# A PEER layer's gathers: expert dots of two units moved to TensorE, repeated experts left out

**Profiler page.** How to read it: one execution, slowest core, us unless ns; L and a number is a source line. 1 busy time by engine, 2 the same in 40 slices (tenths; PEclk the granted TensorE clock), 3 DMA queues, 4 the chain that set the end, 5 groups by cost and what they waited for, 6 DMA issues and landing times.

```text
span 757.3 us, 5144 instructions; the slowest of 8 cores (752.3 to 757.3 us)
## 1 busy us (share of the span) xinstructions
PE 421.7 (56%) x2060; PEld 135.7 (18%) x2060; DVE 268.9 (36%) x418; ACT 77.8 (10%) x194; POOL 156.3 (21%) x135
## 2 busy tenths in 40 slices
PE   4799998887666666794604660036610076300664
PEld 0122332332111221452301110001100011000111
DVE  0500696221000000267578007781057600377002
ACT  0000012541000010020212000120001100010100
POOL 0000000000000000033587232323222233275100
PEclk9899999999999999898656996559975599855898
DMA  8999999999999999999999999999999999999992
GB/s 249 340 346 345 339 335 337 343 341 340 334 344 346 348 338 332 340 345 344 331 338 340 343 341 329 338 338 340 346 340 328 338 346 341 341 334 341 333 344 78
DMA packets 35213, 250.54 MB, mean 331 GB/s; under 512 B 4050, under 2 KB 4306, under 8 KB 4854
## 3 DMA queue, kind: packets, MB, share of 16 engines
q0 software_dynamic: 18432, 134.23, 51.8%
q1 hardware_dynamic: 16758, 115.99, 45.0%
HBM read 249.68 MB, written 0.52 MB: 330 GB/s over the span
## 4 chain that ended last, share of the span: by engine, by line
DMA 77%; PE 8%; DVE 7%; POOL 4%; issue 1%; SPq 1%; ACT 0%; DVEq 0%; POOLq 0%
DMA ring<-weights 35%; DMA ring<-exp_v,expert 26%; DMA ring<-exp_u,expert 16%; POOL ring L315 4%; PE z L344 2%; DVE prod L879 2%; DVE uc L880 2%; PE sc L614 2%; PE z L394 1%; DVE ring L1049 1%; PE z L397 1%; PE yps L364 1%; PE misc L364 0%; PE sc L367 0%; PE tr L421 0%
## 5 line engine op out<-in xcount | busy, mean ns | idle before, releaser
L614 PE MATMUL sc<-ring,spread 128*64 128x512 f32 x512 | 132.4, 646 | 239.6 <-DMA ring<-exp_v,expert 211.0
L1049 DVE SCALAR_TENSOR_TENSOR ring<-ring,x 128x2048 f32<-128x2048 f32 x64 | 146.8, 2294 | 185.3 <-DMA ring<-exp_u,expert 185.3
L315 POOL DMA_INDIRECT ring<-exp_u,expert x64 | 68.0, 1062 | 332.7 <-DVE expert L1034 211.8
L315 POOL DMA_INDIRECT ring<-exp_v,expert x64 | 86.8, 1356 | 101.2 <-DVE ring L1049 74.4
L344 PE MATMUL z<-ring,xT 128*64 128x512 f32 x384 | 90.6, 602 | 21.6 <-DMA ring<-weights 21.6
L614 PEld LDWEIGHTS sc<-ring,spread 128*64 128x64 f32 x512 | 33.5, 145 | 338.7 <-DMA ring<-exp_v,expert 295.8
L344 PE MATMUL z<-ring,x1T 128*64 128x256 f32 x256 | 36.0, 443 | 13.4 <-DMA ring<-weights 12.0
L344 PE MATMUL z<-ring,mT 128*64 128x512 f32 x128 | 31.0, 604 | 17.8 <-DMA ring<-weights 17.1
L344 PEld LDWEIGHTS z<-ring,xT 128*64 128x64 f32 x384 | 24.4, 136 | 73.8 <-DMA ring<-weights 37.2
L748 ACT ACTIVATE hid_g<-hid 128x8 f32<-128x8 f32 x8 | 1.7, 208 | 299.1 <-DVE ring L1049 299.1
L364 PE MATMUL yps<-ring,xT 128*64 128x512 f32 x64 | 19.1, 676 | 14.6 <-DMA ring<-weights 14.6
(11 more groups left out here) (209 smaller groups left out, 286.3 us busy)
## 6 DMA issues: line engine op xcount, KB each, us to landing
ring<-weights SPq DMA_DIRECT2D x108, 1024.0 KB, 33.7
xT<-x_t SPq DMA_DIRECT2D x1, 1152.0 KB, 10.7
ring<-exp_u,expert POOLq DMA_INDIRECT x64, 40.9
ring<-exp_v,expert POOLq DMA_INDIRECT x64, 40.3
out<-y SPq DMA_DIRECT2D x2, 256.0 KB, 2.1
xT<-x_t SPq DMA_DIRECT2D x1, 384.0 KB, 3.9
par<-params SPq DMA_DIRECT2D x1, 272.0 KB, 13.8
row_sel<-row_sel SPq DMA_DIRECT2D x1, 108.0 KB
```

What stands on the lines that cost most here:

```text
L315: pool.indirect_dma_start(ring[n % RING][:, :], None, table, bass.IndirectOffsetOnAxis(ap=expert[:, unit, k:k + 1], axis=0)).then_inc(gath ...
L614: m = pe.matmul(sc[T * e:T * e + T, b, :], spread[:, unit, k, :], w[:, c:c + B], start=False, stop=last)
L1049: dve.scalar_tensor_tensor(out=row, in0=row, scalar=1.0, in1=x2[:].rearrange("p c f -> p (c f)"), op0=ALU.mult, op1=ALU.mult, accum_out=hi ...
```

**Timings so far.**

| what | value |
|---|---|
| device time, median (range) of 3 | 757.97 us (757.78 to 758.9) |
| the profiled execution, slowest core | 757.3 us; cores 752.3 to 757.3 us |
| busy: PE, DVE, POOL, ACT | 421.7, 268.9, 156.3, 77.8 us |
| moved in all | 250.54 MB, mean 331 GB/s |
| of it by the gathers (queue q0) | 134.23 MB |
| chain that ended last: waits for DMA | 77% of the span |

**Computes.**

```python
D_MODEL, SEQ, PEER_HEADS, N_KEYS, D_KEY, TOPK = 2048, 512, 8, 128, 256, 16

def _peer_chunk(xc, w_peer_q, sub_keys_1, sub_keys_2, expert_u, expert_v):
    C = xc.shape[0]
    q = (xc @ w_peer_q).reshape(C, PEER_HEADS, 2, HALF_KEY)
    s1 = jnp.einsum('chd,nd->chn', q[:, :, 0], sub_keys_1)
    s2 = jnp.einsum('chd,nd->chn', q[:, :, 1], sub_keys_2)
    v1, i1 = lax.top_k(s1, TOPK)
    v2, i2 = lax.top_k(s2, TOPK)
    cand = (v1[..., :, None] + v2[..., None, :]).reshape(C, PEER_HEADS, TOPK * TOPK)
    cidx = (i1[..., :, None] * N_KEYS + i2[..., None, :]).reshape(C, PEER_HEADS, TOPK * TOPK)
    best, pos = lax.top_k(cand, TOPK)
    eidx = jnp.take_along_axis(cidx, pos, axis=-1).reshape(C, PEER_HEADS * TOPK)
    g = jax.nn.softmax(best, axis=-1).reshape(C, PEER_HEADS * TOPK)
    u = expert_u[eidx]                       # rows of 2048 float32
    h = jnp.einsum('cd,ced->ce', xc, u)
    a = jax.nn.gelu(h, approximate=False) * g
    return jnp.einsum('ce,ced->cd', a, expert_v[eidx])
```

**Change tried.** The gathered tiles come in another order: the u tiles of units 0 and 1 first (from the 21st on in turn with those of unit 2), then u of unit 3 in turn with v of unit 2, then v of units 3, 0 and 1. For each gathered row of units 0 and 1 (the owners), the dot is taken with all 64 tokens: TensorE turns the tile by 16 transposes, ScalarE copies them out of PSUM, TensorE multiplies with `x1T`. VectorE's dots remain for units 2 and 3.

Each expert of units 0 and 1 writes its slot number into a 128 x 128 table (first by second half of its index; one-hot matmuls). Units 1 to 3 look their experts up in it. One that a single slot owns, and that the same token has not chosen elsewhere, gets an index out of range, so that neither its u row nor its v row is gathered; its gate is scattered to the owner's cell in a 1 MB array in HBM, zeroed before. That array is read back before the v tiles of units 0 and 1, whose gate tiles are then full rather than diagonal.

```diff
--- before.py
+++ after.py
 ...
+def _tiles():
+    u = [[("u", unit, k) for k in range(TOPK)] for unit in range(UNITS)]
+    v = [[("v", unit, k) for k in range(TOPK)] for unit in range(UNITS)]
+    lead = 4
+    seq = u[0] + u[1][:lead]
+    for k in range(TOPK - lead):
+        seq += [u[2][k], u[1][lead + k]]
+    seq += u[2][TOPK - lead:]
+    for k in range(TOPK):
+        seq += [u[3][k], v[2][k]]
+    return seq + v[3] + v[0] + v[1]
+TILES = _tiles()
+PLACE = {tile: N_W + i for i, tile in enumerate(TILES)}
+DENSE_U = [t for t in TILES if t[0] == "u" and t[1] < OWNERS]
+SPARSE_U = [t for t in TILES if t[0] == "u" and t[1] >= OWNERS]
+ALL_V = [t for t in TILES if t[0] == "v"]
 ...
             m = n - RING
             if m < N_W:
                 return w_used, m + 1
-            unit, r = divmod(m - N_W, 2 * TOPK)
-            return (u_used, TOPK * unit + r + 1) if r < TOPK else (v_used, TOPK * unit + r - TOPK + 1)
+            tile = TILES[m - N_W]
+            if tile in DENSE_U:
+                return bank_turned, 4 * DENSE_U.index(tile) + 4
+            if tile in SPARSE_U:
+                return u_used, SPARSE_U.index(tile) + 1
+            return v_used, ALL_V.index(tile) + 1
 ...
             sp.dma_start(rows[:, :], rows_in).then_inc(con_landed, 16)
             sp.dma_start(row_sel[:, :], row_sel_in).then_inc(con_landed, 16)
-            for n in range(2, N_W):
+            for n in range(2, N_GB):
                 load(n)
+            sp.wait_ge(fill_ready, 1)
+            sp.dma_start(gates.rearrange("(p a c) o -> p a (c o)", p=P, c=B),
+                         zeros[:, :].unsqueeze(1).to_broadcast([P, N_CELL // P // B, B])).then_inc(fill_stored, 16)
+            for n in range(N_GB, N_W):
+                load(n)
+            sp.wait_ge(handed, (UNITS - 1) * TOPK * 16)
+            sp.wait_ge(look_read, (UNITS - 1) * TOPK // 2)
+            sp.dma_start(spread[:, 0:OWNERS, :, :].rearrange("p u k t -> p (u k t)"),
+                         gates.rearrange("(p c) o -> p (c o)", p=P)).then_inc(gates_landed, 16)
             for b in range(2):
 ...
+            def gather(tile):
+                kind, unit, k = tile
+                n = PLACE[tile]
+                if k == 0 and kind == "u":
+                    pool.wait_ge(expert_ready, unit + 1)
+                pool.wait_ge(*freed(n))
+                pool.indirect_dma_start(
+                    ring[n % RING][:, :], None, exp_u if kind == "u" else exp_v,
+                    bass.IndirectOffsetOnAxis(ap=expert[:, unit, k:k + 1], axis=0),
+                    bounds_check=N_EXP - 1, oob_is_err=False).then_inc(gathered[n % RING], 16)
+            def hand(unit, k):
+                if k == 0:
+                    pool.wait_ge(cell_ready, unit)
+                pool.indirect_dma_start(
+                    gates, bass.IndirectOffsetOnAxis(ap=cell[:, unit, k:k + 1], axis=0),
+                    share[:, unit, k:k + 1], None,
+                    bounds_check=N_CELL - 1, oob_is_err=False).then_inc(handed, 16)
+            for tile in TILES[0:TOPK]:
+                gather(tile)
+            pool.wait_ge(fill_stored, 16)
+            for i, tile in enumerate(TILES[TOPK:]):
+                gather(tile)
+                if i < (UNITS - 1) * TOPK:
+                    hand(1 + i // TOPK, i % TOPK)
 ...
+            def claim_experts(unit):
+                pe.wait_ge(first_ready, unit + 1)
+                pe.wait_ge(claims_ready, unit + 1)
+                for k in range(TOPK):
+                    m = pe.matmul(sc[:, 0, 0:NKEY], hot_a[:, k, :], claims[:, k, :], start=k == 0,
+                                  stop=k == TOPK - 1)
+                m.then_inc(claimed, 1)
+            def turn_first(unit, group):
+                if group == 0:
+                    pe.wait_ge(first_ready, unit + 1)
+                if unit > 1 or group:
+                    pe.wait_ge(first_t_ready, 4 * (unit - 1) + group)
+                for q in range(4):
+                    m = pe.transpose(sc[:, 1, P * q:P * q + P], hot_a[:, 4 * group + q, :], ident)
+                m.then_inc(first_turned, 1)
+            def look_up(unit, pair):
+                n = TOPK // 2 * (unit - 1) + pair
+                if pair == 0:
+                    pe.wait_ge(table_ready, min(unit, OWNERS))
+                    pe.wait_ge(swap_read, unit)
+                else:
+                    pe.wait_ge(look_read, n)
+                if pair % 2 == 0:
+                    pe.wait_ge(first_t_ready, 4 * (unit - 1) + pair // 2 + 1)
+                for q in range(2):
+                    m = pe.matmul(sc[:, 0, 2 * P + P * q:2 * P + P * q + P], hot_at[:, 2 * pair + q, :], table[:, :],
+                                  start=True, stop=True)
+                m.then_inc(looked, 1)
+            def swap_heads(unit):
+                pe.wait_ge(eid_ready, unit + 1)
+                pe.wait_ge(table_ready, min(unit, OWNERS))
+                if unit > 1:
+                    pe.wait_ge(look_read, TOPK // 2 * (unit - 1))
+                c = NKEY + TOPK * (unit - 1)
+                pe.matmul(sc[:, 0, c:c + TOPK], swap[:, :], eid[:, unit, :], start=True, stop=True).then_inc(swapped, 1)
+            unit_queries(1)
+            unit_turn(1)
+            unit_scores(1)
+            claim_experts(0)
+            unit_queries(2)
+            unit_turn(2)
+            unit_scores(2)
+            swap_heads(1)
+            for group in range(4):
+                turn_first(1, group)
+            for pair in range(TOPK // 2):
+                look_up(1, pair)
+            unit_queries(3)
+            claim_experts(1)
+            unit_turn(3)
+            unit_scores(3)
             for v in (V_LN2G, V_LN2B):
 ...
+            def turn_expert_rows(i):
+                w = slot(n_u(*DENSE_U[i][1:]))
+                for j in range(4):
+                    if i == 0:
+                        if j < 2:
+                            pe.wait_ge(rq_t_ready, UNITS)
+                        else:
+                            pe.wait_ge(ln_set, 8)
+                    else:
+                        pe.wait_ge(bank_read, 4 * (i - 1) + j + 1)
+                    bank = tr[:, j, :] if j < 2 else z[:, j - 2, :]
+                    for q in range(4):
+                        m = pe.transpose(bank[:, P * q:P * q + P], w[:, B * j + P * q:B * j + P * q + P], ident)
+                    m.then_inc(bank_turned, 1)
+            def dense_hidden(i):
+                if i == 0:
+                    pe.wait_ge(keys_read, UNITS - 1)
+                else:
+                    pe.wait_ge(hid_held, i)
+                x1_of = turned(x1T)
+                for kt in range(KD):
+                    if kt % 4 == 0:
+                        pe.wait_ge(bank_read, 4 * i + kt // 4 + 1)
+                    e, c = kt % 2, P * (kt % 4)
+                    m = pe.matmul(yps[T * e:T * e + T, 0:P], x1_of(kt), u_rows[4 * (i % 2) + kt // 4][:, c:c + P],
+                                  start=kt < 2, stop=kt >= KD - 2)
+                m.then_inc(hid_summed, 1)
+            def turn_hidden(i):
+                pe.wait_ge(hid_held, i + 1)
+                if i == 0:
+                    pe.wait_ge(keys_read, UNITS)
+                elif i % 2 == 0:
+                    pe.wait_ge(hid_ready, i // 2)
+                c = T * (i % 2)
+                pe.matmul(misc[:, c:c + T], held[:, i % 2, :], pick_t[:, :], start=True, stop=True).then_inc(hid_turned, 1)
 ...
+            for i in range(N_DENSE + 2):
+                if i < N_DENSE:
+                    turn_expert_rows(i)
+                if 1 <= i <= N_DENSE:
+                    dense_hidden(i - 1)
+                if i >= 2:
+                    turn_hidden(i - 2)
+                unit, step = 2 + i // 7, i % 7
+                if unit < UNITS:
+                    if step == 1:
+                        swap_heads(unit)
+                    if step in (1, 2):
+                        for group in (2 * step - 2, 2 * step - 1):
+                            turn_first(unit, group)
+                    if step >= 3:
+                        for pair in (2 * step - 6, 2 * step - 5):
+                            look_up(unit, pair)
 ...
             for b in range(2):
                 pe.matmul(sc[:, b, :], alpha_i[:, :], x1[:, b, :], start=True, stop=False)
+            for i, (_, unit, k) in enumerate(ALL_V):
+                w = slot(n_v(unit, k))
+                if unit < OWNERS:
+                    pe.wait_ge(dense_a, unit + 1)
+                else:
+                    pe.wait_ge(a_ready, TOPK * (unit - OWNERS) + k + 1)
+                last = i == len(ALL_V) - 1
+                for b in range(2):
+                    for e in range(2):
+                        c = B * (2 * b + e)
+                        m = pe.matmul(sc[T * e:T * e + T, b, :], spread[:, unit, k, :], w[:, c:c + B],
+                                      start=False, stop=last)
+                    if last:
```

(198 more changed lines are left out.)

113 lines of the change are left out of this document (90 added, 23 removed).

**Estimate beforehand.** Bound by the DMA stream: about 715 us if fed without a break, but some 55 us of idle DMA until 512 us, then DMA-bound work ending near 776 us; taken as 770 us for possible overlap, range 728 to 800.

**Outcome.** New time over old: 1.0823, so slower.

The changed kernel took 820.7 us (818.94 to 822.6 in four runs) against 757.88 us of the kernel before on the same chip: ratio 1.0823, 95% interval 1.0806 to 1.0841, 63 us slower. The forecast was 770 us in a range of 728 to 800. Timed again on another chip it took 812.15 us against 769.85 us, ratio 1.0541 (1.0513 to 1.0568), 42 us slower. In some executions the cores of one die show a lower granted clock and take longer; the ratios with intervals, and the 776.9 us further on, leave these out.

What follows compares the result with a forecast made beforehand.

Steps and rivals of the forecast that it cites:

- What is saved: Gathers of units 1 to 3: left-out rows make 16.8 of 128 tiles, 52 us; 2 MB of gates give back about 6 us.
- The first hole in the DMA stream: First 20 gathered tiles, from about 380 us: TensorE needs 5.1 us a tile, the DMA 3.1; look-ups and their transposes add 30 us.
- tile 19: Last of the first 20 gathered tiles, all dense: its ring slot is free at 380 + 102 + 30 = 512 us.
- The idle time of that hole: DMA up to 512 us: it would have been through 34 tiles at about 456 us, so some 55 us idle.
- From there the work is DMA-bound: After 512 us: 80 tiles' worth at 3.1 us, 6 us of gates and a 10 us tail end it near 776 us.
- uneven queues: DMA queues: their unevenness and the gates' small scatters together give back perhaps 4 us of the saving.
- The faster alternative: Dense tile costs 4 us, look-ups hide behind VectorE, idle stretch shrinks to some 15 us: about 730 us; chance of faster 0.31.

**Why the prediction was wrong in size.**

It forecast a slowdown, 770 us, and the kernel took 820.7 us (63 us more than before) on one chip and 812.15 us (42 us more) on another. The main cause: TensorE freed and GpSimd refilled the ring's 14 buffers more slowly than the DMA engines worked through what had been issued, so a kernel that had lived on an unbroken 340 GB/s left 111 us of DMA time idle (worked out from the GB/s between 360 and 640 us) and got back only some 50: 55 us of gathers saved, less 6 us for the gate array. Of that, on one chip, 35 us are the issue of 48 scatters on GpSimd (812.15 us with them, 813.40 us with scatters that write nothing, 776.79 us without). The rest is the dense dots and look-ups on TensorE: without the scatters, cutting the dots to a quarter brought 769.69 us to 742.49 us, and leaving out the look-ups of units 2 and 3 instead brought 746.31 us, about 20 us of it theirs.

- **What is saved.** Predicted 16.8 tiles, 52 us, less 6 us for zeroing and reading the gate array. Measured: the gathers moved 18.7 MB less, 17.8 tiles, and the other queue 2.2 MB more. Right. That left-out rows really free the DMA was assumed and holds: their packets remain (144 a gather) but the stream keeps 340 GB/s.
- **The first hole in the DMA stream,** from about 390 to 520 us. Predicted: the first 20 gathered tiles are all dense, TensorE frees a slot every 5.1 us where the DMA needs 3.1, the look-ups add 30 us, and tile 19 is free at 512 us. Measured: 516 us. The mechanism was right; that the sum held is partly luck, as its errors cancelled: TensorE came to the dense tiles at 392 us, not 380, and a tile took 4.78 us at a granted clock of 0.81 where it had been put at 5.1 us at a clock near 1. At 1.00 it takes 4.0 us. The 0.81 was on all eight cores of the first profile, and on another chip the same kernel ran at 0.91 to 1.00 there. For 20 tiles the difference makes some 15 us, an estimate that no run separates: between the two chips the changed kernel differed by 9 us, and the kernel before by 12 us the other way.
- **The idle time of that hole** was put at 55 us and was about 75 us. I had counted 34 tiles, nearly all whole, as moved by then. From 360 to 520 us the stream moved 28 MB (the four stretches' GB/s times 40 us), 27 tiles: some rows were left out, and the last gathers had only just been issued.
- **The step that failed: "From there the work is DMA-bound".** The 48 small scatters of gates were counted with the uneven queues at "perhaps 4 us". They measured 35 us. Every indirect DMA costs GpSimd 1.3 us whatever it moves (1.0 us and a gap of 0.3 us), and mostly 2.2 to 3.4 us when it begins during one of VectorE's 2.29 us dots. One scatter behind each gather made 3.48 us a pair, where the DMA needed about 2.5 us for a tile whose rows are partly left out. The row for it was on the page before: GpSimd's 64 gathers of `expert_u` at a mean of 1,062 ns and the 64 of `expert_v` at 1,356 ns, the longest 3.04 us. A saving on the DMA made GpSimd the next limit: at 3.1 us a tile it had had about half its time to spare.
- **The faster alternative** (730 us: a 4 us dense tile, look-ups hidden) had its first condition met, 4.0 us at full clock, and was still not near: with dense dots alone in TensorE's loop, no look-ups of units 2 and 3 and no scatters the kernel took 746.31 us (760.68 us before, on that chip), and TensorE was busy without a gap from 400 to 480 us while the DMA share fell to 0.71.

That the 35 us are GpSimd's time, and not what the scatters write or the standstills of some cores, is shown by four cores that had no standstill: their spans were 798 to 804 us with scatters, 793 to 798 us with scatters that write nothing, and 764 to 767 us without. Whether a better order can win them back is half open. With the scatters moved to where GpSimd waited anyway, four cores gained 13 us in the mean, and the kernel nothing (811.41 against 811.5 us): on the other four, among them the slowest, pieces in which work that was ready did not start added up to 20 to 39 us, against 4 to 20 us with the scatters in their old places. What causes these was not found out.

**What to carry to other kernels.**

In a kernel that lives on one unbroken DMA stream, a ring slot must be freed and a new transfer issued within the time of one transfer, on every engine that has a part in it; leaving out bytes shortens that time, so count the consumer's and the issuer's time per tile against the new, shorter one. A small indirect DMA cost its issuer here as much as a large one: count them, not their bytes. And work moved onto another engine has to be spread over the stream; bunched at its start (20 dense tiles in a row against a ring of 14) it empties the queue (here 75 us of idle DMA by 520 us). No run here spread it, so what that would give is not measured.

**What the runs showed of the hardware that I had not expected.**

- An indirect scatter of 128 numbers of 4 bytes, a scatter of none and a gather of 1 MB all take GpSimd 1.0 us and a gap of 0.3 us (a gather 0.93 us in the kernel before). One that begins during a VectorE instruction with two operands in SBUF (2.29 us) ends 0.85 to 0.90 us behind it, and so takes up to 3.1 us; one that begins shortly before it keeps its 1.0 us, and VectorE's instruction its 2.29 us.
- A gathered row whose index is out of range still appears as a packet but moves no bytes (18,432 packets with 134.23 and with 115.90 MB), and costs the stream nothing that can be seen (341 GB/s beside such rows).
- With scatters, the cores of one die had pieces of up to 12 us in which ScalarE and VectorE did not start work that was ready; without scatters at most 7 us in all. The cause is open.
- The same instructions were granted a clock of about 0.81 on all cores of one chip and of 0.91 to 1.00 on those of two others, which by the estimate above is worth some 15 us here, since TensorE paced the kernel there.
